# A two-layer diffusion backbone on one core: the opening cut into two column halves

## The diff under test

- The first modulation group is loaded and multiplied in two column halves: eight loads of 0.5 MB for columns 0 to 511 of shift and scale, then eight for columns 512 to 1023. Each half has its own product bank, row, turn into columns, and application to four feature tiles.
- Between the halves the weights of `mq` and `mk` are loaded into buffers outside the ring (`first_mq` and `held`).
- The raw tokens are turned token tile by token tile, each as soon as its norm is there, between the modulation products; VectorE copies two token tiles and ScalarE two.
- `mq0`, `mq1`, `mk0` and `mk1` accumulate side by side in four banks, one feature tile after another, with the second half's modulation products between the first of them; `gate_parts` comes after the fifth feature tile and `gate_rows` after the sixth. ScalarE takes `mq0` after the gates, and in layer 0 the gate rows are turned after the first half of the values.
- Filler products, whose results nothing reads (`keep_clock`), stand in the opening and, in layer 1, in the stretch of the router.

```diff
@@ -117,14 +117,19 @@
     return [(o, u - first) for o, first in SUMMED[l].items() if first <= u < first + KD]
+HALVES = (range(4), range(4, 8))
+FIRST_DONE = ("first_", "")
 def weight_loads(layer):
-    loads = [("mod", *MOD_GROUPS[0], k) for k in range(KD)] if layer == 0 else []
+    loads = [("modcols", q, k) for q in range(2) for k in range(KD)] if layer == 0 else []
     for c, ks in zip((C_MQ, C_MK, C_MV, C_MV + BLK, C_NQ, C_NK, C_NV), FIRST_SUMMED):
         if c in (C_NQ, C_NV):
             loads.append(("max", layer, int(c == C_NV)))
-        loads.append(("in", layer, c, BLK))
+        if layer or c not in (C_MQ, C_MK):
+            loads.append(("in", layer, c, BLK))
         if layer == 0:
             loads += [("mod", *MOD_GROUPS[1], k) for k in ks]
     loads += [("in", layer, C_CKV, C_NQ - C_CKV)]
...
@@ -152,14 +157,17 @@
 PROJECTIONS = ["gate_parts", "mq0", "gate_rows", "mq1", "mk0", "mk1", *(f"mv{h}{t}" for h in range(2) for t in range(4)),
       "nq0", "nq1", "nk0", "nk1", *(f"nv{t}" for t in range(4)), "ckv", "kr_parts", "cq0", "cq1", "kr", "ckv_sum", "cq_sum",
       "mo0", "mo1", *(f"q{h}" for h in range(HEADS)), "k0", "k1", *(f"v{t}" for t in range(4)), "mo2", "mo3"]
+FIRST_PROJECTIONS = ["gate_parts", "gate_rows", "mq0", "mq1", "mk0", "mk1"]
 PROJECTION_BANK, BANK_USED_BY = [], []
 def _assign_banks():
     turn = 0
-    for name in 2 * PROJECTIONS:
-        if name[:2] in ("nq", "nk", "nv"):
+    for i, name in enumerate(FIRST_PROJECTIONS + (2 * PROJECTIONS)[len(FIRST_PROJECTIONS):]):
+        if i < len(FIRST_PROJECTIONS):
+            b = (4, 7, 0, 1, 2, 3)[i]
+        elif name[:2] in ("nq", "nk", "nv"):
             b = 7
         else:
...
@@ -579,6 +588,14 @@
                         nt_ = T - L.t0
                         load(n, w_slot(n)[:, 0:4 * nt_].rearrange("p (u t) -> p u t", u=4),
                              maxima[l, 4 * half:4 * half + 4, L.tq].rearrange("(a u) t -> a u t", a=1).to_broadcast([P, 4, nt_]))
+                    elif kind == "modcols":
+                        q, k = lw, a[0]
+                        if q == 1 and k == 0:
+                            for w, col in ((first_mq, C_MQ), (held, C_MK)):
+                                sp.dma_start(w[:, :].rearrange("p (k n) -> p k n", k=KD),
+                                             w_in[0, :, col:col + BLK].rearrange("(k p) n -> p k n", p=P)).then_inc(sem(f"first_landed_{col}"), 16)
+                        load(n, w_slot(n)[:, 0:D].rearrange("p (v n) -> p v n", v=2),
+                             w_mod[0, k * P:(k + 1) * P, 0:2 * D].rearrange("p (v q n) -> p v q n", v=2, q=2)[:, :, q])
                     elif kind == "mod":
                         load(n, w_slot(n), w_mod[lw, a[1] * P:(a[1] + 1) * P, a[0] * SLOT:(a[0] + 1) * SLOT])
                     elif kind == "in":
...
@@ -890,12 +916,17 @@
                 for _ in range(n):
                     pe.matmul(ps[:, 1, 0:cols], ident[:, :], X[:, 3, 0:cols], start=True, stop=True)
-            def mod_product(o, k):
-                w = next_slot()
+            def keep_clock(n, b):
+                for _ in range(n):
+                    pe.matmul(ps[:, b, 0:P], ident[:, :], ident[:, :], start=True, stop=True)
+            def first_mod(q, k):
+                w = next_slot()[:, 0:D].rearrange("p (j n) -> p j n", j=4)
                 for j in range(4):
-                    mm = pe.matmul(ps[32 * j:32 * j + 32, 6, :], cT[:, k, :], w[:, 512 * j:512 * j + 512],
-                                   start=k == 0, stop=k == KD - 1, skip_group_check=True)
+                    mm = pe.matmul(ps[32 * j:32 * j + 32, 5 + q, 0:256], cT[:, k, :], w[:, j, :], start=k == 0, stop=k == KD - 1,
+                                   skip_group_check=True)
                 mm.then_inc(used, 1)
...
@@ -927,6 +958,16 @@
                         mod_sum(o, mod_acc)
                     if u == first + KD + 2:
                         mod_turn(o)
+            def first_mod_turn(q):
+                pe.wait_ge(sem(FIRST_DONE[q] + "mod_row"), 1)
+                if q:
+                    pe.wait_ge(sem("first_mod_col"), 1)
+                for i in range(2):
+                    b = 2 * q + i
+                    mm = transpose(ps[:, 7, 128 * i:128 * i + 128], mod_tmp[:, 128 * b:128 * b + 128], P)
+                mm.then_inc(sem(FIRST_DONE[q] + "mod_tr"), 1)
...
-            def first_turn():
-                pe.wait_ge(sem("n1_xn"), 4)
-                for k in range(KD):
-                    if k >= 2:
-                        pe.wait_ge(sem("raw_lat"), k - 1)
-                        pe.wait_ge(sem("raw_ctx"), k - 1)
-                    for t in range(4):
-                        mm = transpose(ps[:, 2 * (t // 2) + k % 2, (t % 2) * P:(t % 2 + 1) * P], xn1[:, t, k * P:(k + 1) * P], P)
+            def first_turn(t):
+                pe.wait_ge(sem("n1_xn"), t + 1)
+                for b in range(2):
+                    if t >= 2:
+                        pe.wait_ge(sem("raw_ctx"), 2 * (t - 2) + b + 1)
+                    for i in range(4):
+                        mm = transpose(ps[:, 2 * (t % 2) + b, P * i:P * i + P], xn1[:, t, (4 * b + i) * P:(4 * b + i + 1) * P], P)
                     mm.then_inc(sem("n1_tr"), 1)
             pj = [0]
@@ -996,12 +1036,14 @@
                     pe.wait_ge(sem("vrow_ready"), 1)
                     transpose(ps[:, 7, 0:30], vrow[0:30, :], 30).then_inc(sem("vrow_tr"), 1)
                     pe.wait_ge(sem("vcol_ready"), 1)
-                    for k in range(KD // 2):
-                        mod_product(0, k)
-                    first_turn()
-                    for k in range(KD // 2, KD):
-                        mod_product(0, k)
-                    mod_turn(0)
+                    for t, ks in enumerate(((0, 1, 2), (3, 4), (5,), (6, 7))):
+                        for k in ks:
+                            first_mod(0, k)
+                            if k < 6:
+                                keep_clock(3, 6)
+                        first_turn(t)
+                    first_mod_turn(0)
+                    keep_clock(4, 6)
                 else:
                     for t in range(4):
                         pe.wait_ge(sem("diag_ready"), t + 1)
@@ -1015,16 +1057,37 @@
                 pe.wait_ge(sem("wgp_ready"), before("wgp_ready", l) + 1)
-                def first_rows_mq0(w):
-                    assert pj[0] == pj_index(0, "mq0")
-                    pj[0] += 1
+                def first_rows(k, names):
+                    for name in names:
+                        w, col = (first_mq, C_MQ) if name[:2] == "mq" else (held, C_MK)
+                        pe.wait_ge(sem(f"first_landed_{col}"), 16)
+                        j = int(name[2])
+                        mm = pe.matmul(ps[:, PROJECTION_BANK[pj_index(0, name)], :], w[:, :].rearrange("p (k n) -> p k n", k=KD)[:, k, j * P:(j + 1) * P],
+                                       hT[:, k, :], start=k == 0, stop=k == KD - 1, skip_group_check=True)
+                        if k == KD - 1:
+                            assert pj[0] == pj_index(0, name)
+                            pj[0] += 1
+                            mm.then_inc(sem("proj_ready"), 1)
+                def first_projections():
                     for k in range(KD):
                         pe.wait_ge(sem("n1_lat"), k + 1)
                         pe.wait_ge(sem("n1_ctx"), k + 1)
-                        mm = pe.matmul(ps[:, PROJECTION_BANK[pj_index(0, "mq0")], :], w[:, k, 0:P], hT[:, k, :],
-                                       start=k == 0, stop=k == KD - 1)
-                    mm.then_inc(sem("proj_ready"), 1)
+                        first_rows(k, ("mq0", "mq1"))
+                        if k == 3:
+                            first_mod_turn(1)
+                        first_rows(k, ("mk0", "mk1"))
+                        if k < 3:
+                            for b in ((0, 1), (2, 3, 4, 5), (6, 7))[k]:
+                                first_mod(1, b)
+                        if k == 4:
+                            pe.wait_ge(sem("n1_lat"), KD)
+                            pe.wait_ge(sem("n1_ctx"), KD)
+                            parts_of("gate_parts", lambda k: mgw[:, k, :])
+                        if k == 5:
+                            gate_rows()
...
@@ -1039,34 +1102,43 @@
                                        start=k < 4, stop=k >= 4, skip_group_check=True)
                     mm.then_inc(sem("proj_ready"), 1)
-                w = blk(next_slot())
+                def gate_rows():
+                    pe.wait_ge(sem("proj_taken"), pj_index(l, "gate_parts") + 1)
+                    project(l, "gate_rows", lambda b: b[:, :], [(gate_sum.rearrange("p f d h -> p (f d h)"), gate_parts)])
                 if l == 0:
-                    first_rows_mq0(w)
-                    parts_of("gate_parts", lambda k: mgw[:, k, :])
+                    first_projections()
+                    first_mods(0)
```

(141 more changed lines are left out.)

## The program it belongs to

```python
for l in range(DEPTH):                                   # DEPTH = 2
    mod   = jax.nn.silu(c)     @ w_mod[l] + b_mod[l]     # (1024) @ (1024, 6144)
    mod_c = jax.nn.silu(c_ctx) @ w_mod[l] + b_mod[l]
    sh1, sc1, gt1, sh2, sc2, gt2 = jnp.split(mod[:, None, :], 6, axis=-1)   # mod_c the same way
    h  = rmsnorm(x,  g_pre1[l]) * (1.0 + sc1)  + sh1
    hc = rmsnorm(xc, g_pre1[l]) * (1.0 + scc1) + shc1
    y, y_c = token_mixers(h, hc, w_in[l], ...)           # h @ w_in[l]: mq, mk, mv, gates mg, ...
    x = x + gt1 * rmsnorm(y, g_post1[l])
    h2 = rmsnorm(x, g_pre2[l]) * (1.0 + sc2) + sh2
    x = x + gt2 * rmsnorm(expert_choice_ffn(h2, w_router[l], w_e1[l], w_e3[l], w_e2[l]), g_post2[l])
    # layer 0 does the same for xc
return x
```

## The kernel as it stood

| | before |
|---|---|
| time, median of 3 | 1851.47 us (1851.15 to 1856.98) |
| the profiled execution's own time | 1856.05 us |
| its span in the profile | 1854.2 us |
| TensorE busy | 1623.2 us (88%) |
| VectorE busy | 640.2 us (35%) |
| ScalarE busy | 345.9 us (19%) |
| GpSimd busy | 258.7 us (14%) |
| HBM read | 525.84 MB, 284 GB/s over the span |
| mean granted TensorE clock | 0.943 of full speed |
| chain of waits that ended last | TensorE 60%, DMA 33%, VectorE 4% |

### One profiled run, no edit

One profiled execution on the slowest core, in us unless ns is written; L12 is line 12 of the kernel. 1 busy time (PEld: TensorE's weight loads), 2 busy tenths in 40 slices (PEclk: granted clock), 3 DMA queues, 4 the chain that ended last, 5 costly groups with the idle time before them and its releaser, 6 DMA issues.

```text
span 1854.2 us, 23320 instructions
## 1 busy us (share of the span) xinstructions
PE 1623.2 (88%) x9663; PEld 927.2 (50%) x9663; DVE 640.2 (35%) x1196; ACT 345.9 (19%) x878; POOL 258.7 (14%) x275
## 2 busy tenths in 40 slices
PE   6999999999999989989898899999989667676766
PEld 2656466677785423324222477778875223232222
DVE  3665346577743212122020424356522111110101
ACT  3223344111132100100001422442230000000001
POOL 5002221344311000000000001325600000000000
PEclk9999999999999999999999999999999977786778
DMA  9525005264686999999999533237887999999996
GB/s 369 196 69 167 1 1 182 91 220 161 237 316 241 353 422 421 422 420 421 421 420 422 220 105 74 81 111 252 297 319 318 420 421 421 421 420 421 421 421 284
DMA packets 132052, 528.44 MB, mean 285 GB/s; under 512 B 9966, under 2 KB 74644, under 8 KB 76396
## 3 DMA queue, kind: packets, MB, share of 16 engines
q1 hardware_dynamic: 129260, 523.64, 71.6%
q0 software_dynamic: 2688, 3.32, 0.9%
HBM read 525.84 MB, written 1.07 MB: 284 GB/s over the span
## 4 chain that ended last, share of the span: by engine, by line
PE 60%; DMA 33%; DVE 4%; issue 2%; ACT 1%; SPq 0%; DVEq 0%; ACTq 0%
DMA ring<-in_w_e_dram 31%; PE ps L974 14%; PE ps L1280 11%; PE ps L1554 9%; PE ps L1389 4%; PE ps L1333 4%; PE ps L1580 4%; PE ps L886 2%; PE ps L1487 2%; PE ps L1211 2%; PE ps L1117 2%; PE ps L1515 1%; PE ps L1233 1%; DMA ring<-in_w_in_dram 1%; PE ps L1522 1%
## 5 line engine op out<-in xcount | busy, mean ns | idle before, releaser
L1554 PE MATMUL ps<-ring,arena 128*32 128x256 f32 (+1 forms) x2832 | 378.2, 511 | 107.9 <-DMA ring<-in_w_e_dram 104.8
L1554 PEld LDWEIGHTS ps<-ring,arena 128*32 128x32 f32 (+1 forms) x2832 | 122.5, 130 | 343.0 <-DMA ring<-in_w_e_dram 172.1
L1580 PE MATMUL ps<-ring,arena 128*32 128x256 f32 (+1 forms) x1496 | 208.6, 539 | 66.1 <-DMA ring<-in_w_e_dram 64.5
L974 PE MATMUL ps<-arena,ring 128*128 128x512 f32 (+1 forms) x464 | 169.0, 520 | 0.0
L1580 PEld LDWEIGHTS ps<-ring,arena 128*32 128x32 f32 (+1 forms) x1496 | 67.2, 135 | 203.6 <-issue 101.6
L2505 DVE COPY arena<-ps 32x512 f32<-32x512 f32 (+1 forms) x124 | 68.6, 553 | 276.8 <-PE ps L1580 275.5
L1635 ACT ACTIVATE arena<-ps 128x256 f32<-128x256 f32 (+5 forms) x236 | 101.3, 437 | 297.7 <-PE ps L1280 170.9
L1952 ACT ACTIVATE arena<-ps 128x512 f32<-128x512 f32 (+1 forms) x32 | 15.7, 491 | 729.5 <-PE ps L1554 729.5
L2498 DVE TENSOR_TENSOR arena<-arena,ps 128x512 f32<-128x512 f32 (+1 forms) x32 | 17.7, 555 | 379.2 <-PE ps L1554 379.2
L2041 DVE SCALAR_TENSOR_TENSOR arena<-ring,cT,arena 128x2048 f32<-128x2048 f32 x49 | 127.7, 2641 | 10.4 <-DMA ring<-in_w_mod_dram 9.6
L974 PEld LDWEIGHTS ps<-arena,ring 128*128 128x128 f32 x464 | 86.8, 190 | 74.8 <-issue 71.0
(11 more groups left out here) (259 smaller groups left out, 1779.6 us busy)
## 6 DMA issues: line engine op xcount, KB each, us to landing
ring<-in_w_e_dram SPq DMA_DIRECT2D x362, 1024.0 KB, 15.4
ring<-in_w_in_dram SPq DMA_DIRECT2D x44, 1024.0 KB, 9.9
ring<-in_w_mod_dram SPq DMA_DIRECT2D x40, 1024.0 KB, 9.3
arena<-in_w_e_dram SPq DMA_DIRECT2D x17, 1024.0 KB, 7.7
ring<-in_w_out_dram SPq DMA_DIRECT2D x8, 1024.0 KB, 10.9
arena<-in_w_mod_dram SPq DMA_DIRECT2D x8, 1024.0 KB, 13.3
arena<-in_w_br_ml_dram SPq DMA_DIRECT2D x8, 512.0 KB, 7.1
ring<-maxima SPq DMA_DIRECT2D x2, 1024.0 KB, 6.3
```

Source lines behind the costliest of these rows:

```text
L974: mm = pe.matmul(o(ps[:, PROJECTION_BANK[i], :]), a, b, start=k == 0, stop=k == len(pairs) - 1)
L1554: mm = pe.matmul(ps[M * j:M * j + M, m, 0:NW], XSTs[l][e // GROUP % 2][:, kk, e % GROUP, 0:M], w[:, k, j * NW:(j + 1) * NW], start=kk == 0 ...
L1580: mm = pe.matmul(ps[M * j:M * j + M, 3, 0:NW], lhs, w[:, k, j * NW:(j + 1) * NW], start=kk == 0, stop=kk == KD - 1)
```

## Timing with the edit

Run time stayed within half a per cent, up by 0.38%.

The changed kernel took 1859.93 us (median of 9; 1857.54 to 1862.56), beside 1851.24 us for the kernel before (median of 9): a ratio of 1.0038, with a 95% interval of 1.0027 to 1.0049. By the ratio that is 0.38%, or 7.0 us, slower; the two medians are 8.7 us apart. The span in the profile grew by only 3.3 us, to 1857.5; the profiled execution of before had taken 1856.05 us, above its own median, so the two spans understate the difference.

A forecast was written before the change was run, and what follows sets the result against it. The opening was taken as bound first by the weight stream, then TensorE. About 9 us off the values' start, most of it kept, and 1 us from layer 1's fillers led to 1842 us, range 1836 to 1850.

The forecast's parts named there:

- The first projection starts sooner and at full clock: Opening, TensorE: feature tiles 0 to 2 from about 25.5 us, projections at full clock (6.92 us each); before, start at 35.51.
- The projections end near 61 us, 9 us sooner: Opening, TensorE: 27.7 us projections, about 4 half-width products, 3 gates and turns, perhaps 1 waiting; done near 61, against 69.7.
- The gate rows come no earlier (about 50 us), and the sums behind them finish some 7 us sooner: Opening: gate rows at about 50 us; VectorE's second-group sums, 18.8 us for four after the gates, finish some 7 us sooner.
- The values start when the projections are done, and most of the 9 us is kept, as TensorE has some 4 us of slack against the sums at the first scores: End of opening: values start about 9 us sooner; with about 4 us of TensorE slack at first scores, most remains.
- What is won in the opening moves all later stages along: After the opening: later stages wait for slots that TensorE frees and should move along; no separate size given.
- The fillers of layer 1 give 0 to 2 us: Layer 1: its filler products gain 0 to 2 us, counted as 1.
- The strongest way to the other side: Opening: fillers and early products delay turns, clock falls, VectorE's sums hold scores, layer 1 fillers lengthen path: 1853 us; no own chance.

## Afterwards

### Why the prediction was wrong

The forecast was 1842 us, 9 us faster than before; the changed kernel is about 7 us slower (ratio 1.0038, 1.0027 to 1.0049).

**The main cause.** The new order makes TensorE ask sooner for something that VectorE delivers later. Ahead of the values, TensorE waits for the third of VectorE's eight sums for the second modulation group. VectorE does that sum only behind the gate chain. Before, the chain ended at 61.2 us, the third sum 4.7 us later (a quarter of the 18.76 us for four sums), and TensorE asked at 69.7: no wait. After, TensorE's projections end at 64.1 us, but `gate_rows` moved back, from 47.97 to 56.23 us, so the third sum ends at 73.96. TensorE stands idle for 10.0 us. Its clock falls meanwhile to the half rate, and the two halves of the values take 16.95 and 14.03 us where both took 27.84 together. In the two profiles the balance is 5.6 us won by the projections, 10.0 lost in the idle stretch and 3.1 lost to the slow values: 7.5 us, and the first weighted scores are 7.6 us late. With the one wait moved behind the first half of the values and all work kept, the kernel took 1848.61 us, 0.9979 of the kernel before (0.9969 to 0.9988): 0.59% less than with the wait where the change has it. That is inside the range of the forecast (1836 to 1850 us), but still 6.6 us above its 1842.

**Step by step.**

- *The first projection starts sooner and at full clock.* Right in kind: 27.8 us instead of 35.5, and a granted clock of 1.00 from 30 to 40 us instead of 0.71.
- *The projections end near 61 us, 9 us sooner.* Mis-sized: 64.1 us, 5.6 sooner. Most of the miss is the start, 2.3 us later than the 25.5 that was put; the work from there took 36.3 us where 35.7 were put.
- *The gate rows come no earlier (about 50 us), and the sums behind them finish some 7 us sooner.* Wrong. The gates need all eight feature tiles, so they hang on the second half. Its last loads were put at about 37 us, but the sixth of the eight landed at 38.3 us and the last products, which stand behind the third feature tile's projections, ended at 43.6. Even with the opening's fillers taken out, the loads landed 1.35 us apart and the products ended at the same place. Put among the interleaved projections, `gate_rows` began at 56.23 us. The sums behind the gate chain started 8.2 us later and ended 8.0 us later (106.8 against 98.9). With both gate products moved ahead of the fifth feature tile, `gate_rows` began 5.2 us sooner, the idle stretch was 3.2 instead of 10.0 us, and the kernel took 0.9999 of the kernel before (0.9988 to 1.0011).
- *The values start when the projections are done, and most of the 9 us is kept, as TensorE has some 4 us of slack against the sums at the first scores.* This is the step that failed. The slack was read at the scores alone (before, VectorE was done there at 104.3 us and TensorE came at 108.4). The wait for the third sum, which the program has between the projections and the values, had 3.8 us of slack before (65.9 against 69.7) and was put at nothing. The third sum ended 17.9 us after `gate_rows` began before the change and 17.7 us after. So an estimate from the forecast's own times (`gate_rows` at 50 us, projections done at 61) has it end near 68 us and hold TensorE for some 7 us. The later gate rows made that 10.0.
- *What is won in the opening moves all later stages along.* Right, with the other sign: the lag of 7.6 us at the first scores is 7.2 to 7.9 us through the rest of layer 0. With the third sum's wait moved it held less well: a lead of 6.3 us over the kernel before at 565 us was 3.5 us at 1125 us. Between them lie the first layer's experts, where waits for loads of expert weights stand in the chain. Why the lead shrank was not tested.
- *The fillers of layer 1 give 0 to 2 us.* Right in kind, and a little more than put: in the profiles the router stretch ran at a clock of 1.00 instead of 0.50 to 0.60 and was 2.5 us shorter. The time of the kernel before with these fillers alone (0.9990, 0.9979 to 1.0002) doesn't settle the gain by itself.
- *The strongest way to the other side* was near: it had the sums hold the scores and the clock fall. But it put the fall in the opening, and it blamed fillers and early products. Without the opening's fillers the kernel took 1860.29 us, no less than with them, so they are not the cause.

The granted clock sat at 0.50 in full windows of the idle stretch and at 1.00 in busy ones. The Trainium skill, "TensorE: Matmul & The Clock Gate", Part 1, names two states of the gate, 1.2 GHz for an idle engine and 2.4 GHz for a busy one; the trace agrees, and the values in between (0.70, 0.75) can be read as windows that hold both.

What stays open: 1.7 us that the changed kernel regained in layer 1's attention (a lag of 7.2 us at 1212 us, of 5.5 at 1225). The kernels with the gates moved forward and without the opening's fillers regained the same there, the kernel with the moved wait nothing, though all run the same instructions. The single profiles also leave the size of the lag open: in another profile of the old opening the first weighted scores came 2.1 us sooner, at 106.34 us.

### What to carry to other kernels

When an engine is to reach a wait sooner, price that wait again: find what the producer does ahead of it, and whether the change moves that the other way. Here a semaphore with 3.8 us of slack turned into 10 us of idling because an unrelated chain, the gates, stood before the sum on VectorE's queue and had been pushed back by 8 us. Price the wait with the forecast's own times: those already gave some 7 us of idling. A wait that only keeps the bookkeeping of ring slots in order belongs where the engine needs it, not where the slots were taken.

### What the runs showed of the hardware

Each pause ahead of the values cost TensorE more than its length. After 10.0 us of idling, the next 64 matmuls took 16.95 us instead of 13.9, or 15.84 us in the kernel without the opening's fillers; after 3.2 us (with the gates moved forward), they still took 15.7 us. So the loss behind a pause was 1.8 to 3.0 us, and it differed by 1.1 us behind two pauses of one length. The granted clock was 0.50, 0.54 and 0.57 in the window of 4 us at the start of these stretches, and 1.00 where no pause stood ahead of the values. In layer 1, two groups of five filler products around the router's waits cut the twelve 512-column matmuls behind them from 8.07 (one profile) to 5.32 us (five), although nothing reads their results. But the same kind of filler in the opening, where the stream of loads set the pace, changed nothing: `gate_rows` began at 56.16 us without and at 56.23 us with them. The granted clock was 1.00 from 10 to 50 us in both.
